# Router of a mixture-of-experts layer: how the shift rows, the logit sums and the last top-k values pass through TensorE

### What is the reference?

```python
def expert_choice_ffn(h, w_router, w_gate, w_up, w_down):
    ...
    cap = CAPACITY_FACTOR * n // N_EXPERTS          # 64 latent rows, 16 prompt rows
    aff = jax.nn.softmax((xf @ w_router).astype(jnp.float32), axis=-1)
    gate, idx = lax.top_k(aff.T, cap)
    xs = xf[idx]
    hid = jax.nn.silu(jnp.einsum('ecd,edf->ecf', xs, w_gate)) * jnp.einsum('ecd,edf->ecf', xs, w_up)
    ye = jnp.einsum('ecf,efd->ecd', hid, w_down) * gate[..., None].astype(xf.dtype)
    y = jnp.zeros_like(xf).at[idx.reshape(-1)].add(ye.reshape(-1, shp[-1]))
...
    sh1, sc1, gt1, sh2, sc2, gt2 = ...              # 6 rows of 2048, one set each for latent and prompt tokens
    x = x + gt1 * (merged @ w_out)
    h2 = rmsnorm(x, g_norm2) * (1 + sc2) + sh2
    x = x + gt2 * expert_choice_ffn(h2, ...)
```

### What does the change do?

Four edits, all in the router:

1. The shift rows are loaded a second time, as 32 rows of 128 (16 for each kind of token), and one transpose of these replaces 16 matmuls that picked two columns each out of the 80 x 2048 broadcast. ScalarE's copies read them in the other order.
2. The logits of the prompt tokens and the shift columns (PSUM bank 1) are formed ahead of those of the latent tokens (bank 0). ScalarE copies bank 1 while bank 0 is formed, and TensorE forms the two shift sums and the sum of the prompt tile beside the copy of bank 0.
3. The values found by top-k are transposed after the last max, during the search for their indices.
4. The prompt's part of the turned indices is formed behind the latent part and the flip. VectorE copies the two parts apart, and takes the prompt's gather index straight from PSUM.

```diff
--- before.py
+++ after.py
@@ -303,6 +303,7 @@
         x1T = [area(18000 + 4 * (TOK + 2) * (c % 3), 4, TOK + 2) for c in range(4)]
         r_pad = area(27408, NT, 16)
         kept = area(25728, 4, 2)
+        shift_rows = area(17408, P)
         wrt = area(12800, KT, 32)
         lgT = area(13312, TOK + 2)
         affT = area(25856, TOK)
@@ -744,6 +745,9 @@
             scale2_chunk(0)
             scale2_chunk(1)
             store_x1(0)
+            for who in range(2):
+                pool.dma_start(shift_rows[KT * who:KT * who + KT, :], mod_dram[who, 3 * D:4 * D].rearrange("(k p) -> k p", p=P))\
+                    .then_inc(br_ld, 16)
             scale2_chunk(2)
             store_scaled(0)
             store_x1(1)
@@ -1285,11 +1289,8 @@
                 product(P_OUT, n * KT, KT, bank_free, wo_pe)
 
             pe.wait_ge(sq_part, 3 * NT)
-            pe.wait_ge(br_ld, 32)
-            for k in range(KT):
-                mm = pe.matmul(ps[:, 7, 2 * k:2 * k + 2], arows[0:CAP, k * P:(k + 1) * P], ident[0:CAP, CAP_L - 1:CAP_L + 1],
-                               start=True, stop=True)
-            mm.then_inc(n2_tr, 1)
+            pe.wait_ge(br_ld, 64)
+            pe.transpose(ps[:, 7, 0:2 * KT], shift_rows[0:2 * KT, :], ident[0:2 * KT, 0:2 * KT]).then_inc(n2_tr, 1)
 
             def x1_transposes(c, t):
 
@@ -1314,11 +1315,12 @@
                     pe.wait_ge(wr_ld, 16)
                     pe.wait_ge(wo_rd, 4 * NT + 2)
                 pe.wait_ge(n2_cp, NT * (c + 1) + 1)
-                for bank, lo, hi in ((0, 0, LAT), (1, LAT, TOK + 2)):
+                for bank, lo, hi in ((1, LAT, TOK + 2), (0, 0, LAT)):
                     for g in range(4):
                         mm = pe.matmul(ps[32 * g:32 * g + 32, bank, 0:hi - lo], wrt[:, 4 * c + g, :], x1T[c][:, g, lo:hi],
                                        start=(c == 0), stop=(c == 3), skip_group_check=True)
-                mm.then_inc(lg_pe, 1)
+                    if bank == 0 or c == 3:
+                        mm.then_inc(lg_pe, 1)
 
             def chunk_transposes(c):
                 for t in range(NT):
@@ -1333,26 +1335,40 @@
             logits(2)
             logits(3)
 
+            def logit_sum(t):
+                return pe.matmul(ps[:, 2, PLACE[t] * NE:(PLACE[t] + 1) * NE], lgT[:, t * P:(t + 1) * P], group_sum,
+                                 start=True, stop=True)
+
+            pe.wait_ge(lg_cp, 1)
+            pe.wait_ge(n2_cp, 4 * NT + 1)
+            for who in range(2):
+                pe.matmul(ps[:, 2, (NT + who) * NE:(NT + who + 1) * NE],
+                          lgT[:, TOK + who:TOK + who + 1].to_broadcast([P, P]), group_sum, start=True, stop=True)
+            logit_sum(4)
             pe.wait_ge(lg_cp, 2)
-            pe.wait_ge(n2_cp, 4 * NT + 1)
-            for t in range(NT):
-                pe.matmul(ps[:, 2, PLACE[t] * NE:(PLACE[t] + 1) * NE], lgT[:, t * P:(t + 1) * P], group_sum, start=True, stop=True)
-            for who in range(2):
-                mm = pe.matmul(ps[:, 2, (NT + who) * NE:(NT + who + 1) * NE],
-                               lgT[:, TOK + who:TOK + who + 1].to_broadcast([P, P]), group_sum, start=True, stop=True)
+            for t in range(4):
+                mm = logit_sum(t)
             mm.then_inc(lr_pe, 1)
             pe.wait_ge(af_r, 1)
             for i in range(2):
                 mm = pe.transpose(ps[0:ROWS, 5, i * P:(i + 1) * P], aff[:, 0, 3 * i:3 * i + 3, :].rearrange("p t e -> p (t e)"), ident)
             mm.then_inc(af_tr, 1)
+            def turned_rows(i, v):
+                pe.transpose(ps[0:CAP_L, 7, i * ROWS:(i + 1) * ROWS], v[0:ROWS, 0:CAP_L], ident[0:ROWS, 0:ROWS]).then_inc(tk_tr, 1)
+
+            def prompt_rows(i, v):
+                return pe.matmul(ps[CAP_L:CAP, 7, i * ROWS:(i + 1) * ROWS], v[0:ROWS, 0:CAP_C], ident[0:ROWS, 0:ROWS],
+                                 start=True, stop=True)
+
             pe.wait_ge(tk_d, 1)
-            for i, v in enumerate((vals, idxf)):
-                at = slice(i * ROWS, (i + 1) * ROWS)
-                pe.transpose(ps[0:CAP_L, 7, at], v[0:ROWS, 0:CAP_L], ident[0:ROWS, 0:ROWS])
-                mm = pe.matmul(ps[CAP_L:CAP, 7, at], v[0:ROWS, 0:CAP_C], ident[0:ROWS, 0:ROWS], start=True, stop=True)
+            turned_rows(0, vals)
+            prompt_rows(0, vals)
+            pe.wait_ge(tk_d, 2)
+            turned_rows(1, idxf)
+            pe.wait_ge(tk_d, 3)
+            pe.matmul(ps[0:CAP_L, 6, 0:2 * NE], flip, tkT[0:CAP_L, :, NE:2 * NE], start=True, stop=True).then_inc(tk_tr, 1)
+            mm = prompt_rows(1, idxf)
             mm.then_inc(tk_tr, 1)
-            pe.wait_ge(tk_d, 2)
-            pe.matmul(ps[0:CAP_L, 6, 0:2 * NE], flip, tkT[0:CAP_L, :, NE:2 * NE], start=True, stop=True).then_inc(tk_tr, 1)
 
             def xs_transposes(lo, hi, done, bank=0):
 
@@ -1695,7 +1711,7 @@
                     out_pieces(sp, act, n + 1, 0, AHEAD)
 
             act.wait_ge(n2_tr, 1)
-            shifts = ps[:, 7, 0:2 * KT].rearrange("p (k w) -> p k w", w=2)
+            shifts = ps[:, 7, 0:2 * KT].rearrange("p (w k) -> p k w", w=2)
             for c in range(4):
                 to = x1T[c][:, :, TOK:TOK + 2] if c < 3 else kept
                 a = act.activation(to, shifts[:, 4 * c:4 * c + 4, :], ACT.Copy)
@@ -1719,8 +1735,9 @@
             act.activation(x1T[3][:, :, TOK:TOK + 2], kept[:, :, :], ACT.Copy)
             copy_x1T(3)
             act.wait_ge(lg_pe, 4)
+            act.activation(lgT[:, LAT:TOK + 2], ps[:, 1, 0:CTX + 2], ACT.Copy).then_inc(lg_cp, 1)
+            act.wait_ge(lg_pe, 5)
             act.activation(lgT[:, 0:LAT], ps[:, 0, :], ACT.Copy).then_inc(lg_cp, 1)
-            act.activation(lgT[:, LAT:TOK + 2], ps[:, 1, 0:CTX + 2], ACT.Copy).then_inc(lg_cp, 1)
             act.wait_ge(af_e, 1)
             act.activation(aff[:, 0, 0:NT], aff[:, 0, 0:NT], ACT.Exp).then_inc(af_e, 1)
             act.wait_ge(x1_st, 16 * 4)
@@ -1746,7 +1763,7 @@
 
             split_expert(0, 0, AHEAD)
             for i, done in enumerate((tk_tr, xs_first, xs_tr)):
-                act.wait_ge(done, 1 if i else 3)
+                act.wait_ge(done, 1 if i else 5)
                 dst, src = first_xs_parts[i]
                 act.activation(xsT[:, 0, dst:dst + src.shape[1], :], src, ACT.Copy).then_inc(xs_h if i else af_cp, 1)
 
@@ -2144,21 +2161,27 @@
             a = affT[0:ROWS, 0:2 * P]
             for r in range(CAP_L // 8):
                 v = vals[0:ROWS, 8 * r:8 * r + 8]
-                ch.step(dve.max(v, a))
+                if r < CAP_L // 8 - 1:
+                    ch.step(dve.max(v, a))
+                else:
+                    dve.max(v, a).then_inc(tk_d, 1)
+                    dve.wait_ge(tk_d, 1)
                 found = dve.max_index(idxu[0:ROWS, 8 * r:8 * r + 8], v, a)
                 ch.step(dve.match_replace(a, v, a, -1.0) if r < CAP_L // 8 - 1 else found)
             dve.tensor_scalar(idxf[0:ROWS, 0:CAP_L], idxu[0:ROWS, 0:CAP_L], cst[0:ROWS, C_FROM:C_FROM + 1], None, ALU.add)\
                .then_inc(tk_d, 1)
-            dve.wait_ge(tk_tr, 1)
-            dve.tensor_copy(tkT[0:CAP], ps[0:CAP, 7, 0:2 * ROWS].rearrange("p (v c) -> p v c", v=2)).then_inc(tk_d, 1)
-            dve.wait_ge(tk_d, 2)
             dve.wait_ge(tk_tr, 2)
+            dve.tensor_copy(tkT[0:CAP_L], ps[0:CAP_L, 7, 0:2 * ROWS].rearrange("p (v c) -> p v c", v=2)).then_inc(tk_d, 1)
+            dve.wait_ge(tk_d, 3)
+            dve.wait_ge(tk_tr, 3)
             first, turned = tkT[0:CAP_L, :, 0:NE], ps[0:CAP_L, 6, 0:2 * NE].rearrange("p (v c) -> p v c", v=2)
             ch.step(dve.tensor_tensor(tkD[0:CAP_L], first, turned, ALU.subtract))
             ch.step(dve.scalar_tensor_tensor(tkI[0:CAP_L, :], tkD[0:CAP_L, 0, :], 0.0, tkD[0:CAP_L, 1, :], ALU.is_ge, ALU.mult))
             ch.step(dve.tensor_tensor(tkI[0:CAP_L, :], tkI[0:CAP_L, :], turned[:, 1, :], ALU.add))
             dve.tensor_copy(gidx[0:CAP_L, :], tkI[0:CAP_L, 0:1])
-            dve.tensor_copy(gidx[CAP_L:CAP, :], tkT[CAP_L:CAP, 1, 2 * NE:2 * NE + 1]).then_inc(gi_cp, 1)
+            dve.wait_ge(tk_tr, 4)
+            dve.tensor_copy(gidx[CAP_L:CAP, :], ps[CAP_L:CAP, 7, 5 * NE:5 * NE + 1]).then_inc(gi_cp, 1)
+            ch.step(dve.tensor_copy(tkT[CAP_L:CAP], ps[CAP_L:CAP, 7, 0:2 * ROWS].rearrange("p (v c) -> p v c", v=2)))
             for dst, n in ((idxT[:, 0:NE], NE), (idxT[:, NE:NE + 2], 2)):
                 dve.tensor_copy(dst[0:CAP_L], tkI[0:CAP_L, 0:n])
                 dve.tensor_copy(dst[CAP_L:CAP], tkT[CAP_L:CAP, 1, 2 * NE:2 * NE + n]).then_inc(tk_cp, 1)
@@ -2193,6 +2216,7 @@
                 v = xs[0:CAP, lo:hi]
                 dve.scalar_tensor_tensor(v, v, xs[0:CAP, D:D + 1], arows[0:CAP, lo:hi], ALU.mult, ALU.add).then_inc(n2_h, 1)
 
+            dve.wait_ge(br_ld, 64)
             dve.wait_ge(ga_is, 1)
             low_expert(0, 0, 2)
             dve.wait_ge(xs_ld, 16)
```

### What does the profiler show before the change?

The page is one execution under the profiler, slowest core; times in us unless marked ns, Lnnn a source line. Parts: engine busy times, 40 slices in busy tenths (PEclk is TensorE's granted clock), DMA queues, the critical chain, the costliest instruction groups (busy, mean ns, idle before and its releaser), DMA issues.

```text
span 2941.5 us, 38430 instructions
## 1 busy us (share of the span) xinstructions
PE 2805.9 (95%) x13865; PEld 2089.0 (71%) x13865; DVE 2165.4 (74%) x2551; ACT 1606.5 (55%) x1967; POOL 299.3 (10%) x201
## 2 busy tenths in 40 slices
PE   6899899999999999999999996999999999999993
PEld 4798648889668888888888884666666666666662
DVE  2436665544878878888775557899999999999994
ACT  4346324443864444434434445777777777777773
POOL 0000000000000000000013000112211121111111
PEclk9999999999999999999999997999999999999997
DMA  9822352222014454444474446999999999999994
GB/s 372 301 72 72 115 179 83 81 67 67 1 58 158 144 176 144 161 160 154 161 272 140 139 157 238 402 403 386 387 382 387 389 389 385 378 389 390 390 389 179
DMA packets 168807, 683.53 MB, mean 232 GB/s; under 512 B 14396, under 2 KB 14556, under 8 KB 110780
## 3 DMA queue, kind: packets, MB, share of 16 engines
q1 hardware_dynamic: 153360, 613.45, 55.0%
q0 software_dynamic: 13280, 68.51, 7.7%
q10 hardware_dynamic: 2064, 0.26, 0.1%
HBM read 650.59 MB, written 31.65 MB: 232 GB/s over the span
## 4 chain that ended last, share of the span: by engine, by line
PE 92%; DVE 3%; ACT 2%; DMA 2%; issue 1%; POOL 0%; DVEq 0%; POOLq 0%; SPq 0%
PE ps L895 39%; PE ps L1385 24%; PE ps L1412 12%; PE ps L914 5%; PE ps L921 3%; PE ps L1361 1%; PE ps L1197 1%; PE ps L1186 1%; PE ps L1168 1%; PE ps L1064 1%; PE ps L859 1%; DMA ring<-w_mod 1%; PE ps L1029 1%; DVE ar L1924 0%; PE ps L1045 0%
## 5 line engine op out<-in xcount | busy, mean ns | idle before, releaser
L895 PE MATMUL ps<-split_weights,split_tokens 128*128 128x512 f32 x5040 | 1160.8, 391 | 3.7 <-issue 2.9
L895 PEld LDWEIGHTS ps<-split_weights,split_tokens 128*128 128x128 f32 x5040 | 944.9, 188 | 210.9 <-issue 9.3
L1385 PE MATMUL ps<-split_experts,split_xsT 128*80 128x512 f32 x3072 | 708.5, 392 | 0.0
L490 ACT ACTIVATE split_weights<-ring 128x512 fp32r<-128x512 f32 x384 | 242.9, 632 | 733.0 <-PE ps L895 610.4
L1385 PEld LDWEIGHTS ps<-split_experts,split_xsT 128*80 128x80 f32 x3072 | 454.6, 148 | 251.2 <-issue 1.1
L494 DVE TENSOR_TENSOR split_weights<-ring,split_weights 128x512 fp32r<-128x512 f32 x384 | 266.5, 694 | 448.5 <-ACT split_tokens L491 446.0
L2189 DVE TENSOR_TENSOR split_experts<-hT,split_experts 128x2048 fp32r<-128x2048 f32 x240 | 539.5, 2285 | 38.0 <-ACT split_experts L1745 38.0
L1745 ACT ACTIVATE split_experts<-hT 128x2048 fp32r<-128x2048 f32 x240 | 460.4, 1924 | 122.1 <-PE ps L1385 86.4
L1412 PE MATMUL ps<-split_experts,split_hidT 128*80 128x512 f32 x1536 | 359.9, 393 | 0.0
L1412 PEld LDWEIGHTS ps<-split_experts,split_hidT 128*80 128x80 f32 x1536 | 225.5, 148 | 120.9
L497 DVE TENSOR_TENSOR split_tokens<-hT,split_tokens 128x640 fp32r<-128x640 f32 x304 | 249.8, 822 | 0.0
(11 more groups left out here) (290 smaller groups left out, 1992.3 us busy)
## 6 DMA issues: line engine op xcount, KB each, us to landing
ring<-w_mod SPq DMA_DIRECT2D x96, 1024.0 KB, 5.7
hT<-w_exp_gate SPq DMA_DIRECT2D x80, 1024.0 KB, 7.7
hT<-w_exp_up SPq DMA_DIRECT2D x80, 1024.0 KB, 8.0
hT<-w_exp_down SPq DMA_DIRECT2D x80, 1024.0 KB, 7.5
ring<-w_in SPq DMA_DIRECT2D x64, 1024.0 KB, 5.1
ring<-w_exp_gate SPq DMA_DIRECT2D x32, 1024.0 KB, 7.3
ring<-w_exp_up SPq DMA_DIRECT2D x32, 1024.0 KB, 7.5
ring<-w_exp_down SPq DMA_DIRECT2D x32, 1024.0 KB, 9.5
```

The source lines that it names most:

```text
L490: self.eng.activation(spW[:, s, 0, :], raw, ACT.Copy)
L895: mm = pe.matmul(ps[:, b, :], spX[:, s, x, b * P:(b + 1) * P], spW[:, s, w, :], start=(k == 0 and x == w), stop=(k == n_k - 1 and x == 1))
L1385: mm = pe.matmul(ps[0:CAP, bank + i, :], xsT[:, x, k, :], spE[:, s, w, col:col + BANK], start=(k == 0 and x == w), stop=(k == KT - 1 and x ...
```

### How long did it take before?

| what | before |
|---|---|
| time, median of 3 runs | 2943.34 us |
| profiled execution: its own time, span | 2943.3 us, 2941.5 us |
| TensorE matmul busy | 2805.9 us (95%) |
| last output-projection matmul ends (chain) | 1746.07 us |
| first expert matmul starts | 1797.78 us |
| first gather issued (line 767) | 1788.48 us |
| granted TensorE clock, 1740 to 1748 us | 1.00 |
| granted TensorE clock, 1756 to 1762 us | 1.00 |
| weight loads of the DMA queue waiting for VectorE to free a slot, 1797 to 2870 us | 837.8 us, 374 times |
| chain that ended last: TensorE, VectorE, ScalarE, DMA | 92%, 3%, 2%, 2% |

### What was expected?

The router was taken as bound by a chain from the last output-projection matmul to the first expert matmul. Terms of 5.7 + 1.0 + 0.65 us (3.9 + 0.9 + 0.65 without the clock), weighted, gave 2936.5 us, range 2934.9 to 2938.6.

### What happened to the run time?

Change in run time: -0.2%.

| what | before | after |
|---|---|---|
| median of 20 executions each | 2944.72 us (2940.2 to 2950.1) | 2939.06 us (2935.2 to 2943.56) |
| ratio after to before | | 0.998, 95% interval 0.9973 to 0.9987 |
| profiled execution: its own time, span | 2943.3 us, 2941.5 us | 2936.68 us, 2934.8 us |

The kernel is 5.7 us faster by the medians; the interval of the ratio stands for 3.8 to 8.0 us. The 20 executions of before have a median 1.4 us above that of the first three.

A forecast was written before the change was run, and what follows sets the result against it.

The forecast's parts named there:

- One transpose of 0.2 us instead of the 4.24 us, and 5.7 us for this part if the clock holds: Router's shift rows: following transposes of x1 start 3.9 to 4.0 us earlier; gain 5.7 us at full clock, 3.9 without.
- VectorE's sum as the next limit: Router's square root: it needs VectorE's sum, ending at 1757.21 us whatever TensorE does, which caps the first part at 5.7 us.
- 0.9 to 1.1 us at the logit sums, by doing three of them beside the last copy: Router's logit sums: TensorE's 0.88 us idle time goes, plus 0.1 to 0.2 us if the clock stays up.
- 0.6 to 0.7 us at the turned indices, the added copy free: Router's top-k: of VectorE's 1.12 us wait, 0.6 to 0.7 us goes; the added prompt copy costs nothing.
- The gain carries to the end: After the router: time lost there reaches the end in full, because the expert loop is bound by TensorE.
- strongest way to the other side: Later transposes and first expert matmuls: clock falls earlier or returns later, giving back the gain and more, about 2944 us.
- About 6.8 us off 2943.3, a range of 2934.9 to 2938.6: Whole kernel: weighted sum of the router terms, giving 2936.5 us.
- within 0.2%: Whole kernel: time changes by no more than 0.2% either way; chance 0.32.
- the one given 0.65: Whole kernel: faster by over 0.2%, below 2937.4 us; chance 0.65.
- The two clock cases of the router: Router total: 7.3 us gained with the clock held, thought more likely, or 5.4 us without.

The follow-up runs named there:

- a second set: The changed kernel, unedited, run again (11 executions) beside the kernel before (33 executions): 2938.66 us against 2945.08 us, ratio 0.9977.

### Why was the prediction right in its mechanism and wrong in its time?

The main cause of the measured gain is that TensorE no longer spends 4.24 us on 32 instructions of two columns each and, because of it, no longer runs the following transposes at half clock. With this edit alone, ScalarE's copies of the transposed rows ended 14.0 us after the last projection matmul, as with the full change, against 19.7 us before: 5.7 of the 7.8 us by which the router became shorter. Three terms make it up: the transposes start 3.85 us earlier, 40 of them take 2.67 us less, and 0.78 us of this is lost again in a wait for VectorE, which leaves 5.74 us. In the traced execution with this edit alone the router as a whole was only 4.9 us shorter, because the clock fell under the short matmuls of the logit sums. The whole kernel was 3.4 us faster by the medians.

**One transpose of 0.2 us instead of the 4.24 us, and 5.7 us for this part if the clock holds.** Right, and the reason too. The transpose took 0.24 us, and those behind it started 3.85 us earlier, a little under the 3.9 to 4.0 us forecast. The granted clock stayed at 1.00 (2.4 GHz) where it had been at 0.50 (1.2 GHz) for 6.8 us, and 40 transposes took 4.59 us instead of 7.26. (The prediction dated the fall at 1750 us, where the row that it read begins; it came at 1748.7 us, while the two-column matmuls were still running.) A kernel in which dense matmuls of the same 4.24 us stood in the place of the two-column ones kept the clock at 1.00 and ended the copies 2.4 us earlier than the kernel before. So the low clock came with the two-column matmuls, and not with the length of that stretch or the DMA burst beside it: it was there in all three traces with them and in none of the five without. The Trainium skill ("TensorE: Matmul & The Clock Gate", Part 4) says that the full clock does not engage for transposes in transpose mode. The traces of the changed kernel do not bear it out here, with 1.00 over 4.6 us of transposes alone.

**VectorE's sum as the next limit.** Right: the square root waited 0.78 us for it, the part gave 5.73 us, and with half of these squares left out the copies ended 0.77 us earlier still.

**0.9 to 1.1 us at the logit sums, by doing three of them beside the last copy.** It was 1.24 us in the first pair of traces: the 0.88 us of idle time, and 0.36 us where 0.1 to 0.2 were forecast for the clock. The two sums of the shift columns (four instructions) took 1.00 us in the kernel before, at 0.50, and 0.62 us in the changed one, at 1.00. The term depends on when the clock falls under these short matmuls: in a second execution of the changed kernel it was 0.7 us (3.71 against 4.40 us), and with the shift edit alone this stretch was 0.85 us longer than before.

**0.6 to 0.7 us at the turned indices, the added copy free.** It was 0.75 us, and from the copy to the gather's issue 2.70 us passed in both kernels.

**The gain carries to the end.** It did, but for 0.4 us in the first expert. There the clock came back to full 3.0 us after the first expert matmul instead of 2.2 us; at half speed the additional 0.8 us cost 0.4. Busy times by stretch around the change of the clock, in the kernel before and in the changed one:

```profile
1799.80:1800.80 1.00, 1.00 (x5) 0.60 (x5) 1.00 (x3) 1.00 (x1) 0.72 (x2) 0.93 1.09 459
```

```profile
1792.40:1793.40 1.00, 1.00 (x4) 0.51 (x3) 0.99 (x3) 1.00 (x1) 0.60 (x2) 0.54 1.04 442
```

The sum of the prediction had no term for it, though its strongest way to the other side was of this kind: a clock that comes back later, under the first expert matmuls. The amount varies: in all eight traces the first expert took longer the later the clock came back, from 69.68 us with 2.0 us (the kernel before) to 70.69 us with 4.2 us (the changed kernel with half of the last squares left out). The experts behind it ran alike (959.93 and 959.94 us). The end was 0.3 us longer in this pair, within the 114.0 to 114.4 us of the eight traces.

**About 6.8 us off 2943.3, a range of 2934.9 to 2938.6.** This is the step that failed. The median came out at 2939.06 us, 2.6 us above the forecast and 0.5 us above the range. That is the outcome "within 0.2%", which was given 0.32, and not the one given 0.65. The gain itself was forecast well enough: 6.8 us against 5.7 by the medians of 20 executions, 3.8 to 8.0 by the interval, and 6.8 by the ratio of a second set (6.4 by its medians). What was off most is the level it was taken from, the median of three executions, and with it the width. The two clock cases of the router stand for 2936.0 and 2937.9 us on that level; the range went 1.1 us below and 0.7 us above them, both less than the 1.4 us by which the level was off. Twenty executions gave 2944.72 us instead of 2943.34, and 33 later ones 2945.08, with single ones from 2940.2 to 2953.9. From 2944.72 the same 6.8 us lead to 2937.9 us, inside the range. So 1.4 of the 2.6 us are the level, and 1.1 us are gain that did not come, which its interval does not tell from nothing.

This spread comes ahead of the router. The last projection matmul ended between 1746.07 and 1759.53 us in eight traces (the two kernels, each twice, and four variants), while the experts 2 to 15 took 959.93 or 959.94 us in each. The 13.5 us between the extremes were all there by 450 us (13.8 us at that point). The chain of waits around the first long run of projection matmuls, in the kernel before and in the kernel with the dense matmuls, whose code is the same up to there:

```profile
435.24 2.16 issue
437.40 66.74 PE ps L895 x285
```

```profile
449.06 2.16 issue
451.22 66.71 PE ps L899 x285
```

The two stretches of 100 us that differ most are ones in which TensorE is idle for part of the time and the clock is below full; busy times of 0 to 100 and 300 to 400 us in the kernel before, then in the one with the dense matmuls:

```profile
0.00:100.00 100.00, 72.76 (x497) 49.23 (x497) 30.79 (x67) 36.34 (x58) 2.86 (x9) 0.97 1.02 371
300.00:400.00 100.00, 90.40 (x507) 55.76 (x507) 66.41 (x132) 36.81 (x82) 5.92 (x11) 0.95 0.44 146
```

```profile
0.00:100.00 100.00, 70.82 (x473) 48.26 (x474) 29.71 (x62) 35.91 (x58) 2.86 (x9) 0.91 0.99 357
300.00:400.00 100.00, 86.15 (x456) 54.29 (x455) 62.96 (x122) 33.55 (x69) 4.86 (x9) 0.92 0.39 132
```

What starts it, the load of the first weights or the clock, was not tested. Also open is the remaining difference between 6.7 us by the two traces (7.8 in the router less 0.4 in the first expert and 0.3 at the end, with 0.4 lost ahead of the router) and 5.7 by the medians. It lies within the interval. Three things that would lower the mean gain were seen. The logit sums took 0.55 us longer in a second execution of the changed kernel than in the first. The first expert took up to 0.9 us longer than before where the clock came back late. And in the changed kernel with the two-column matmuls put back, the low clock lasted 3.4 us instead of 6.8, and the copies ended 1.6 us earlier than in the kernel before: against that execution the shift edit is worth 4.1 us instead of 5.7.

### What carries over to other kernels?

Many tiny matmuls between dense stretches cost twice here: their own time, 3.8 to 4.4 us for 32 instructions in three traces, and the clock of the dense work behind them, another 1.4 to 2.7 us over 40 transposes. One transpose of a compact layout avoided both. When a forecast gain is a few tenths of a per cent, give the range the spread of single executions and of the baseline's median as well as that of the mechanism; here three executions put the baseline 1.4 us too low, more than any single term of the sum was off.

### What did the runs show of the hardware?

- The clock fell 2.8 and 2.7 us after the two-column matmuls began in the two traces of the kernel before, and 3.3 us after in the kernel with them put back; it stayed low for 6.8, 6.8 and 3.4 us, though TensorE ran dense transposes for most of that time.
- The clock came back 2.2 and 2.0 us after the first expert matmul in two executions of the kernel before, and 3.0 and 2.7 us after it in two of the changed kernel. The Trainium skill ("TensorE: Matmul & The Clock Gate", Part 1) says that the place of the change to the full clock differs from run to run; these traces agree.
- The clock came back to 1.00 at 1755.6 us in the kernel before, in the middle of a stretch of float32 transposes of 128 x 128 alone, and it stayed at 1.00 over 40 of them (4.59 us) in the changed kernel.
- 16 matmuls of two columns (32 instructions, 4.24 us) took as long as 5 matmuls of 384 to 512 columns (10 instructions, 4.24 us). In the two other traces with the two-column matmuls they took 4.39 and 3.83 us, the less the later in them the clock fell.
